# Gather of tokens in two slot halves, first expert served from the first half, and the work around the ranks re-placed

### Which function is being tuned?

```python
def grouped_moe(u, w_router, b_router, w1, w3, w2):
    xt = u.reshape(n_tok, d)
    scores = softmax(xt @ w_router)
    sel = (scores + b_router).reshape(n_tok, N_GROUPS, EXPERTS_PER_GROUP)
    g_idx = argmax(sum(top_k(sel, TOP_K)))           # one group per token
    _, loc = top_k(sel_in_group, TOP_K)              # two experts in it
    eid = g_idx[:, None] * EXPERTS_PER_GROUP + loc
    gate = scores at eid, divided by their sum
    # assignments sorted by expert, padded to blocks
    h = silu(xb @ w1[e]) * (xb @ w3[e])              # per block of one expert
    out = scatter-add of gate * (h @ w2[e])
x = layer_norm(ALPHA * x + gate2 * moe(modulate(x)))
```

### What does the change do?

The gather is done in two halves of 256 slots. A PSUM bank now holds two channel groups of one half, each `sorted_ch` copy is of 256 columns, and all copies are made by ScalarE; VectorE made half of them before. VectorE copies the first expert's tokens once the first half is copied; the block count of the first expert is read into its register ahead, and its first slot is the constant 0. The subtraction `x_lo = x_tok - x_hi` moves from GpSimd to VectorE, `x_hi` is made ahead of ScalarE's part of `turn2`, half of the zeroing moves behind the ranks, the mask is signalled one operation earlier, the last ada rows are taken ahead of the block counts, and a small square root on ScalarE stands ahead of the first deviation. `y_two_hi`, `y_two_lo` and `picked` no longer lie over `x_hi`.

```diff
@@ -151,14 +151,15 @@
     uses += [(("turn2", i), "act" if i % 2 == 0 else "dve") for i in range(KD // 2)]
     uses += [(("partial", 0), "dve"), (("logits", 0), "dve")]
     uses += [(("sum", n), "act") for n in LATE] + [(("ranks", 0), "dve")] + [(("ada", n), "dve") for n in LATE]
-    uses += [(("gather", i), "act" if i % 2 == 0 else "dve") for i in range(KD)]
+    uses += [(("gather", half, b), "act") for half in range(2) for b in range(KD // 2)]
     return uses
 
 
 FIRST_BANK = 4
-GATHER_BANK, GATHER_BANKS = 4, 4
+GATHER_BANK = 4
+SLOT_HALF = SLOTS // 2
 FIXED_BANK = {("ranks", 0): 5, ("sum", 10): 6, ("sum", 11): 7, ("ada", 10): 6, ("ada", 11): 7}
-FIXED_BANK.update({("gather", k): GATHER_BANK + k % GATHER_BANKS for k in range(KD)})
+FIXED_BANK.update({("gather", half, b): GATHER_BANK + b for half in range(2) for b in range(KD // 2)})
 
 
 def place_banks(uses):
@@ -224,7 +225,8 @@
         quad_sum = sb("quad_sum", [P, EXPERTS])
         slot_gate = sb("slot_gate", [P, 1])
         brout_sb = sb("brout_sb", [P, EXPERTS])
-        eps = sb("eps", [P, 1])
+        eps, spare = sb("eps", [P, 1]), sb("spare", [P, 1])
+        picked = sb("picked", [P, TT * P], F32R)
         stats = sb("stats", [P, TT, 2, 6])
         aggr = sb("aggr", [P, TT, 2])
         std = sb("std", [P, TT])
@@ -299,8 +301,7 @@
         iota = part(SLOTS)
         tri16 = part(EXPERTS * EXPERTS).rearrange("p (a b) -> p a b", a=EXPERTS)
 
-        y_parts = [split_part(n, shared_base + 4 * (at[0] + i * D), [P, D]) for i, n in enumerate(("y_two_hi", "y_two_lo"))]
-        picked = split_part("picked", shared_base + 4 * (at[0] + 2 * D), [P, TT * P])
+        y_parts = [split_part(n, u_base + 4 * i * D, [P, D]) for i, n in enumerate(("y_two_hi", "y_two_lo"))]
         x_hi, x_lo = (split_part(n, shared_base + 4 * (at[0] + i * TT * D), [P, TT, D]) for i, n in enumerate(("x_hi", "x_lo")))
         at[0] += 2 * TT * D
         assert at[0] <= shared_n
@@ -574,10 +575,6 @@
                 nc.gpsimd.memset(turned, 0.0).then_inc(moe_zeroed, 1)
                 nc.gpsimd.memset(sorted_ch[:, :, SLOTS:SORTED], 0.0).then_inc(moe_zeroed, 1)
                 nc.gpsimd.memset(pick, 0.0).then_inc(moe_zeroed, 1)
-                for t in range(TT):
-                    pool.wait_ge(x_hi_ready, TT * l + t + 1)
-                    nc.gpsimd.tensor_tensor(x_lo[:, t, :], x_tok[:, t, :], x_hi[:, t, :], ALU.subtract).then_inc(x_lo_ready, 1)
-                filled(pool, l, ("turn2", KD // 2 - 1))
                 if l < DEPTH - 1:
                     continue
                 pool.wait_ge(x_step, 2 * TT * (l + 1))
@@ -741,23 +738,28 @@
                     for i in range(2):
                         act.wait_ge(merged_ready, 4 * l + 2 * col + i + 1)
                         nc.scalar.activation(two(merged_hi, col, i), bank(l, ("branch", (1, col), i))[:], ACT.Copy).then_inc(merged_hi_ready, 1)
+                nc.scalar.activation(spare[:], eps[:], ACT.Sqrt)
                 copy_sum(l, BEHIND[0])
                 deviation(l, 1)
                 copy_sum(l, BEHIND[1])
-                turn(l, "turn2", 0, SHIFT2, SCALE2)
                 for t in range(TT):
                     act.wait_ge(ln1_done, TT * l + t + 1)
                     nc.scalar.activation(x_hi[:, t, :], x_tok[:, t, :], ACT.Copy).then_inc(x_hi_ready, 1)
-
+                turn(l, "turn2", 0, SHIFT2, SCALE2)
                 act.wait_ge(max_ready, l + 1)
                 nc.scalar.activation(r_small[:, 1], r_small[:, 0], ACT.Exp).then_inc(exp_ready, 1)
                 for n in LATE:
                     copy_sum(l, n)
-                for k in range(0, KD, 2):
-                    filled(act, l, ("gather", k))
-                    nc.scalar.activation(sorted_ch[:, k, 0:SLOTS], bank(l, ("gather", k))[:], ACT.Identity,
-                                         bias=mod[:, SHIFT2, k:k + 1],
-                                         scale=mod[:, SCALE2, k:k + 1]).then_inc(drained["act"], 1)
+                for half in range(2):
+                    slots = slice(half * SLOT_HALF, (half + 1) * SLOT_HALF)
+                    for b in range(KD // 2):
+                        filled(act, l, ("gather", half, b))
+                        for j in range(2):
+                            k = 2 * b + j
+                            ins = nc.scalar.activation(sorted_ch[:, k, slots],
+                                                       bank(l, ("gather", half, b))[:, j * SLOT_HALF:(j + 1) * SLOT_HALF],
+                                                       ACT.Identity, bias=mod[:, SHIFT2, k:k + 1], scale=mod[:, SCALE2, k:k + 1])
+                        ins.then_inc(drained["act"], 1)
                 act.wait_ge(blocks_ready, l + 1)
                 act.wait_ge(moe_zeroed, 4 * (l + 1))
 
@@ -1155,6 +1157,13 @@
                 norm_rows(l, 1, x_tok, None, None, None, ln1_done)
                 for n in BEHIND:
                     ada_out(l, n)
+
+                def rows_lower(t):
+
+                    dve.wait_ge(x_hi_ready, TT * l + t + 1)
+                    v.tensor_tensor(x_lo[:, t, :], x_tok[:, t, :], x_hi[:, t, :], ALU.subtract).then_inc(x_lo_ready, 1)
+
+                rows_lower(0)
                 turn(l, "turn2", SHIFT2, SCALE2, (1, 3))
 
 
@@ -1178,6 +1187,7 @@
                 red = r_small[:, W0]
                 then(l, v.tensor_reduce(red[:, 0, 0:TT], small(LOG), AX_X, ALU.max))
                 v.tensor_tensor(small(LOG), small(LOG), over(red[:, 0, 0:TT], 2, [P, TT, EXPERTS]), ALU.subtract).then_inc(max_ready, 1)
+                rows_lower(1)
                 dve.wait_ge(exp_ready, l + 1)
                 then(l, v.tensor_reduce(red[:, 0, 2:2 + TT], small(EXP), AX_X, ALU.add))
                 then(l, v.reciprocal(red[:, 0, 4:4 + TT], red[:, 0, 2:2 + TT]))
@@ -1208,10 +1218,10 @@
                 grank = red[:, 1, TT * GROUPS:2 * TT * GROUPS]
                 beaten(gscore.rearrange("p (n g) -> p n g", n=TT), TT, grank.rearrange("p (n g) -> p n g", n=TT), 0, 1)
                 then(l, v.tensor_scalar(grank, grank, 0.5, None, ALU.is_lt))
-                then(l, v.tensor_tensor(groups(small(MASK)), groups(small(CHOSEN)),
-                                        grank.unsqueeze(2).broadcast_to([P, TT * GROUPS, PER_GROUP]), ALU.mult))
-                v.tensor_tensor(small(MS), small(MASK), small(SCORE), ALU.mult).then_inc(mask_ready, 1)
+                v.tensor_tensor(groups(small(MASK)), groups(small(CHOSEN)),
+                                grank.unsqueeze(2).broadcast_to([P, TT * GROUPS, PER_GROUP]), ALU.mult).then_inc(mask_ready, 1)
                 dve.wait_ge(mask_ready, l + 1)
+                then(l, v.tensor_tensor(small(MS), small(MASK), small(SCORE), ALU.mult))
                 then(l, v.tensor_reduce(red[:, 0, 6:6 + TT], small(MS), AX_X, ALU.add))
                 then(l, v.reciprocal(red[:, 0, 8:8 + TT], red[:, 0, 6:6 + TT]))
                 then(l, v.tensor_tensor(small(G), small(MS), over(red[:, 0, 8:8 + TT], 2, [P, TT, EXPERTS]), ALU.mult))
@@ -1241,6 +1251,9 @@
                     v.scalar_tensor_tensor(out=onehot[:, t, :], in0=iota, scalar=red[:, 0, 12 + t:13 + t], in1=onehot[:, t, :],
                                            op0=ALU.is_equal, op1=ALU.add).then_inc(onehot_ready, 1)
 
+                for n in LATE:
+                    ada_out(l, n)
+                after_drain(dve, l, ("ada", LATE[0]))
                 nb = r_small[:, W0 + 5, 0]
                 then(l, v.tensor_scalar(nb, count, float(BLOCK), 1.0, ALU.is_gt, ALU.add))
                 for i in range(2, T // BLOCK):
@@ -1252,9 +1265,9 @@
                 then(l, v.scalar_tensor_tensor(out=small(POS), in0=small(PREF), scalar=1.0, in1=small(MASK),
                                                op0=ALU.add, op1=ALU.mult))
                 v.tensor_scalar(small(POS), small(POS), -1.0, None, ALU.add).then_inc(pos_step, 1)
-                for n in LATE:
-                    ada_out(l, n)
-                after_drain(dve, l, ("ada", LATE[0]))
+                dve.wait_ge(blocks_ready, l + 1)
+                alone(dve)
+                blocks_first = dve.value_load(blocks_i[0:1, 0:1], min_val=1, max_val=T // BLOCK)
                 if l < DEPTH - 1:
                     then(l, v.tensor_tensor(fold[:], mod[:, SCALE1, :], chan_all(l + 1, LNP_B), ALU.mult))
                     then(l, v.tensor_tensor(mod[:, SHIFT1, :], mod[:, SHIFT1, :], fold[:], ALU.add))
@@ -1262,20 +1275,14 @@
                 then(l, v.memset(slot_gate[:], 0.0))
                 dve.wait_ge(x_lo_ready, TT * (l + 1))
                 dve.wait_ge(rows_in, 48 * l + 48)
-                for k in range(1, KD, 2):
-                    row, t = k // 4, k // 2 % TT
-                    if row:
-                        dve.wait_ge(x_step, 2 * TT * l + t + 1)
-                    v.tensor_tensor(x_tok[:, t, :], x_tok[:, t, :], row_buf[:, row, :],
-                                    (ALU.mult, ALU.add)[row]).then_inc(x_step, 1)
```

(61 more changed lines are left out.)

### Where does the old version spend its time?

One profiled execution on the slowest core, in us unless ns is written; L12 is line 12 of the kernel. 1 busy time (PEld: TensorE's weight loads), 2 busy tenths in 40 slices (PEclk: granted clock), 3 DMA queues, 4 the chain that ended last, 5 costly groups with the idle time before them and its releaser, 6 DMA issues.

```text
span 1342.2 us, 22857 instructions
## 1 busy us (share of the span) xinstructions
PE 1230.0 (92%) x9024; PEld 961.7 (72%) x9025; DVE 634.7 (47%) x1272; ACT 442.2 (33%) x577; POOL 572.5 (43%) x265
## 2 busy tenths in 40 slices
PE   4999999999997999889969999999999779999983
PEld 2898999999974555445539989999999555555541
DVE  0285888352147323223352858791248453333335
ACT  1544334356513112112234442434564112122211
POOL 3697867677931000000035979768787200000000
PEclk8899999999998899999989999999999789999997
DMA  9876675656559799999936567645463779999992
GB/s 354 290 255 249 233 270 192 249 188 245 211 202 389 280 420 422 425 422 419 405 130 257 202 217 264 242 168 181 151 220 107 271 291 411 424 417 424 423 422 106
DMA packets 113828, 384.06 MB, mean 286 GB/s; under 512 B 4640, under 2 KB 4896, under 8 KB 104544
## 3 DMA queue, kind: packets, MB, share of 16 engines
q1 hardware_dynamic: 111776, 371.82, 72.0%
q0 software_dynamic: 1984, 11.27, 2.3%
HBM read 382.03 MB, written 1.05 MB: 285 GB/s over the span
## 4 chain that ended last, share of the span: by engine, by line
PE 75%; DMA 10%; DVE 9%; ACT 2%; issue 2%; SPq 1%; POOL 1%; DVEq 0%; ACTq 0%
PE bank L1416 37%; PE bank L1624 15%; DMA ring<-in_w 8%; PE bank L1648 7%; PE bank L1413 6%; PE bank L1389 3%; PE bank L1601 2%; DVE x_tok L943 2%; DMA ring<-in_w_ada 2%; PE bank L1504 1%; ACT shared L773 1%; POOL w_lo L517 1%; PE bank L1636 1%; DVE x_tok L1269 1%; PE bank L1379 1%
## 5 line engine op out<-in xcount | busy, mean ns | idle before, releaser
L517 POOL TENSOR_TENSOR w_lo<-ring,w_hi 128x1024 fp32r<-128x1024 f32 x224 | 546.5, 2474 | 441.8 <-ACT w_hi L658 425.0
L658 ACT ACTIVATE w_hi<-ring 128x1024 fp32r<-128x1024 f32 x224 | 228.2, 1054 | 359.1 <-PE bank L1416 144.1
L1416 PE MATMUL bank<-u_hi,w_hi 128*128 128x256 f32 x1152 | 332.2, 288 | 6.7 <-DVE u_lo L967 2.9
L1416 PE MATMUL bank<-u_lo,w_hi 128*128 128x256 f32 x1152 | 328.5, 285 | 0.0
L1416 PE MATMUL bank<-u_hi,w_lo 128*128 128x256 f32 x1152 | 328.4, 285 | 0.0
L1624 PE MATMUL bank<-ring,shared 128*64 128x256 f32 x2240 | 255.6, 386 | 23.6 <-DMA ring<-in_w 13.0
L1624 PEld LDWEIGHTS bank<-ring,shared 128*64 128x64 f32 x2240 | 163.6, 139 | 124.6 <-issue 30.7
L1416 PEld LDWEIGHTS bank<-u_hi,w_hi 128*128 128x128 f32 x1152 | 223.2, 194 | 15.1 <-issue 5.5
L1416 PEld LDWEIGHTS bank<-u_lo,w_hi 128*128 128x128 f32 x1152 | 223.3, 194 | 0.6 <-issue 0.5
L1416 PEld LDWEIGHTS bank<-u_hi,w_lo 128*128 128x128 f32 x1152 | 223.3, 194 | 0.0
L879 DVE SCALAR_TENSOR_TENSOR bank<-shared,chan_sb,bank 128x256 f32<-128x256 f32 x464 | 183.9, 485 | 0.4 <-DVE shared L1084 0.2
(11 more groups left out here) (219 smaller groups left out, 1462.0 us busy)
## 6 DMA issues: line engine op xcount, KB each, us to landing
ring<-in_w SPq DMA_DIRECT2D x96, 2048.0 KB, 18.1
ring<-in_w_in SPq DMA_DIRECT2D x28, 2048.0 KB, 10.4
ring<-in_w_ada SPq DMA_DIRECT2D x24, 2048.0 KB, 8.2
ring<-in_w_gate SPq DMA_DIRECT2D x12, 2048.0 KB, 8.2
ring<-in_w_branch SPq DMA_DIRECT2D x12, 2048.0 KB, 7.9
ring<-in_w_o SPq DMA_DIRECT2D x4, 2048.0 KB, 8.4
shared<-in_rows POOLq DMA_DIRECT2D x3, 1024.0 KB, 5.0
row_buf<-in_rows POOLq DMA_DIRECT2D x3, 1024.0 KB, 6.6
```

The costliest lines, as they stand in the source:

```text
L517: nc.gpsimd.tensor_tensor(w_lo[:, u % RAW, chunk(c), :], w_raw(u)[:, chunk(c), :], w_hi[:, m % 2, chunk(c), :], ALU.subtract).then_inc(w_l ...
L658: nc.scalar.activation(w_hi[:, m % 2, chunk(c), :], w_raw(u)[:, chunk(c), :], ACT.Copy).then_inc(w_hi_ready, 1)
L1416: ins = mm(banks[i][:, j * T:(j + 1) * T], w[:, k, at_m * P:(at_m + 1) * P], a[:, k, :], **flags)
```

### How long did it take before?

| | |
|---|---|
| time, median of 3 runs | 1341.43 us (1340.76 to 1343.33) |
| profiled execution | 1343.94 us, span 1342.2 us |
| PE busy | 1230.0 us (92%) |
| DVE busy | 634.7 us (47%) |
| mean granted TensorE clock | 0.969 |
| chain that ended last | PE 75%, DMA 10%, DVE 9% |
| layer 0: first matmul of the gather, of the first expert | 424.48 us, 438.38 us |
| layer 1: first matmul of the gather, of the first expert | 1083.34 us, 1096.36 us |
| layer 0: table load of ScalarE ahead of the layer norm's square root | 1.28 us |
| one multiplication or addition of `x_tok` rows on DVE between the gather's copies, four per layer | 1.23 us |
| weight load of 128x128 with contiguous columns (PEld in the product and combine lines) | 0.19 us |
| product matmuls of 256 columns with contiguous weights, 96 in a row | 11.71 us |
| granted clock in 438.4 to 448.1 us and in 448.1 to 520 us | 0.73, 1.00 |

### Did it help?

New time over old: 0.997, so close to no change.

The change makes the kernel 0.3% faster: 1339.51 us (median of 20 runs) against 1343.39 us for the kernel before in 20 runs; the ratio is 0.997 with a 95% interval of 0.9958 to 0.9982.

What follows compares the result with a forecast made beforehand. The prediction took the strict chain router, ranks, one-hot, gather, first expert to bound each layer where the change acts. Gains of 2.1 + 1.3 + 2.7 + 1.7 + 0.4 + 3.1 = 11.3 us from 1341.43 us gave 1330 us, range 1324 to 1337.

Steps and rivals of the forecast that it cites:

- the price of one gather matmul after the halving: Gather of 64 matmuls of 256 columns: about 0.19 us each with strided weights, about 12.4 us in all.
- the sum: Gains in both layers up to and in the first expert: 2.1 + 1.3 + 2.7 + 1.7 + 0.4 + 3.1 = 11.3 us.
- Early service of the first expert: Gather to first expert: VectorE ready near 10.5 us, expert starting some 12.6 us after the gather; gains 1.3 and 0.4 us.
- The strongest way to the other side: Gather: doubled weight loads at 0.33 us each, 21 us, expert about 8 us later per layer, about 1348 us; slower: 0.04.
- Ranks: Stages ahead of the gather: less zeroing ahead, subtraction on DVE, table load moved; gains 2.1 us in layer 0, 1.7 in layer 1.
- Clock: First expert's 64 matmuls, slow after idle TensorE: keeping it busy gives back 2.7 us and 3.1 us.
- savings ahead of the first expert reach the end: Each layer: bringing the first expert forward brings TensorE and the weight stream forward, carrying the 11.3 us to the end.

### Why was the prediction wrong?

**The step that failed: the price of one gather matmul after the halving.** The prediction put a matmul of 256 columns with strided weights at 0.19 us, and so the gather at 12.4 us. It took 15.7 us, 0.245 us per matmul, at a granted clock of 1.00. A matmul of 512 columns with the same strided weights had also taken 0.245 us. The pace is set by the strided weight load, not by the columns; halving the columns doubled the loads and so the gather, from 7.9 to 15.7 us. With the weights laid out side by side (the stride moved to the copies that make them), and all else as changed, the matmuls came at 0.12 us, the expert started 9.1 and 8.5 us after the gather, and the kernel's ratio to before was 0.9901. The Trainium skill, Advanced Engine Details and Errata, section SBUF Cachelines, says that SBUF lines hold 16 bytes and that an access pattern which touches another line with each element pays a penalty. These weights step by eight fp32 values, 32 bytes, and the trace agrees with it: a weight load takes 338 ns with the stride, 192 ns without.

**What that did to the sum.** Instead of gaining 1.3 and 0.4 us between gather and first expert, the change lost 1.8 and 2.6 us. That is 6.1 of the 6.9 us by which the forecast of 11.3 us missed the 4.4 us that the traces show in these stages. With whole banks of 512 columns, a first expert that waits for all of them, and all else as changed, the distance from gather to expert fell from 15.6 to 10.0 us in both layers and the ratio to before was 0.9858. This is the main cause of the small gain: the halved gather gives away 11.3 us (5.7 + 5.6) that the rest of the change had opened up. The ratios differ by 15 us, with intervals that leave 11 to 19; in the traces some 4.6 us more lie between the normalization and the ranks, where the kernel with whole banks ran at a higher granted clock (1.00 and 0.81 against 0.65 and 0.61). Why it did is open.

**Early service of the first expert: VectorE was ready early, but not because of it, and TensorE was not.** The prediction had VectorE ready about 10.5 us after the gather's start; it began the first expert's copy after 9.4 us instead of 12.5. Whole banks gave the same 9.4 us, so this came from the rest of the change: in the trace the 2.18 us of register loads ahead of the copy are gone and ScalarE makes all copies. TensorE came to the expert only 6.2 us later, because the second half of the gather stood in its queue ahead of it. The prediction had seen this order (the gather ends after VectorE is ready) but put the distance at 2 us. Only with contiguous weights did the two halves bring the expert forward, to 9.1 and 8.5 us after the gather's start against 10.0 us with whole banks.

**The strongest way to the other side** in the prediction was this same mechanism, with 0.33 us per matmul taken from the duration of a weight load. That was too dark: loads overlap, and their starts lie 0.245 us apart. The pace stood between the two numbers, and the trace of the kernel before held a sign of it: its strided 512-column gather matmuls came every 0.245 us, while in its chain of waits 96 contiguous products of 512 columns took 21.79 us, or 0.227 us each, and 96 of 256 columns 11.71 us, or 0.122 us each:

```profile
87.82 21.79 PE bank L1413 x96
...
111.46 11.71 PE bank L1416 x96
```

At 512 columns the stride costs 0.02 us, at 256 it costs 0.12. The prediction estimated from the 256-column products and did not ask whether the 0.245 us were the price of the columns or of the load.

**Ranks: the mechanism was right, the size a little too large.** The prediction expected 2.1 and 1.7 us ahead of the gather from half of the zeroing moved behind the ranks, the subtraction moved to VectorE and a table load taken out of the way; 1.64 (0.52 of it from the earlier table load) and 1.55 us were measured. The comparison is not clean: this stage ran at a lower granted clock after than before, 0.65 against 0.79 in layer 0 and 0.61 against 0.65 in layer 1. The small VectorE operation beside the subtraction fell from 1.97 to 0.19 us in layer 0 when GpSimd no longer ran it; in layer 1 it had been only 0.78 us, which the prediction did not look at. With all zeroing ahead of the ranks again the kernel's ratio was 0.9982 instead of 0.997; in time that is not settled, in the traces it cost 0.7 us where TensorE's clock was full and 2.0 us where it was not.

**Clock: right.** The prediction expected 2.7 and 3.1 us back on the first expert, because TensorE would not idle ahead of it; its 64 matmuls went from 9.72 and 10.12 us to 7.06 us. The proof is the kernel before with five idle-filling matmuls between gather and expert: 7.13 us in both layers, ratio 0.9974. With a gap of 2 us the expert also kept its full clock, so the gather need not last until the expert for this: after the 4.8 to 5.7 us of idle time in the kernel before the granted clock was 0.70 to 0.73 over the expert's first two products, a mix of the two levels (1.2 and 2.4 GHz); after 2 us it was 1.00 (2.4 GHz).

**That savings ahead of the first expert reach the end: borne out for a large saving, not shown for a small one.** The whole-bank kernel's layer 0 ended 11.3 us earlier than the changed one's in the profiled executions (685.7 against 697.0 us), where its first expert's products had ended 10.5 us earlier. Between the kernels before and after, 1.3 us in layer 0 and 0.8 us in layer 1 of the saved 2.5 and 1.95 us were lost again from the first expert's products to the end of the layer; these traces do not say whether that is scatter.

### What carries over to other kernels?

Before splitting a matmul by columns, find out what sets its pace: compare the spacing of its starts with that of others at other widths, and if the weights are strided, count loads and not columns. Serving a consumer from the first part of a producer's work gains only if cutting the work in two does not lengthen it, and if the engine that both share, in order, also reaches the consumer early. A stride can be moved but is not free elsewhere: with the values laid out for the weight loads, the two copies ahead of the router took 2.1 us more on ScalarE in each layer.

### What was not expected of the hardware?

- In these traces the spacing of strided weight loads (32 bytes from value to value) is a floor under the matmul: 0.245 us with 256 columns and with 512, where contiguous ones with 256 columns take 0.12 us.
- The same stride in its input doubles a ScalarE copy of 128x1024 fp32 from 1.0 to 2.05 us, and takes a VectorE subtraction with one strided input from 1.23 to 2.03 us.
- The granted clock of the router stage differs between layers of one execution: 1.00 in layer 0 and 0.64 in layer 1 of the kernel with all zeroing ahead, where the ranks came 14.48 and 19.06 us after the normalization. A part of the change worth 1 or 2 us can be read from a stage at the same clock, not from two spans.
